# Moving a wait of TensorE from a unit's last product to the second last product of the unit ahead, in the f32 stages of a decoder block

### What is the reference?

```
h = rmsnorm(x, g_mix)
pu, pv, q, k, v, gate_a, gate_b = split(h @ w_in)         # 512,512,512,128,128,1024,1024
y_a = gelu(pu) * (tril(w_s) @ rmsnorm(gelu(pv)) + b_s)    # in chunks of 128 positions
y_b = sliding_window_attention(q, k, v, sinks, rel_bias)  # window 128
merged = sigmoid(gate_a) * (y_a @ w_pa) + sigmoid(gate_b) * (y_b @ w_pb)
x = x + merged @ w_out
up = causal_depthwise_conv3(rmsnorm(x, g_ffn) @ w_up)
gate, val = split(up)
out = rmsnorm(x + (silu(gate) * val) @ w_down, g_final)
```

### Which lines change?

A new semaphore, `s_pace`, is raised by the second last product of every f32 unit of the pairs and of the mixers (in a mixer unit, the third of the four products of its second half). Ahead of each of these units but the first, TensorE waits until `s_pace` counts all the units ahead of it (`pace`). The wait for the last product inside a pair (L924) is gone. What each unit multiplies, and the order of the work on every engine, stay as they were.

```
+        s_pace = sem("unit_nearly_multiplied")
...
+            paced = [0]
+            def pace():
+                if paced[0]:
+                    pe.wait_ge(s_pace, paced[0])
+                paced[0] += 1
...
-            def tile(u, dst, acts, cols, kn=KD, at0=0, ready=None, step=1):
+            def tile(u, dst, acts, cols, kn=KD, at0=0, ready=None, step=1, paces=False):
                 for k in range(kn):
                     ...
                     mm = pe.matmul(dst, w_tile(u, at0 + k), acts[:, k, cols], start=k == 0, stop=k == kn - 1)
+                    if paces and k == kn - 2:
+                        mm.then_inc(s_pace, 1)
                 return mm

             def pair_job(job, u, acts, cols, ready=None, step=1):
                 open_slot(job)
                 for e in range(2):
                     landed(pe, u + e)
-                    if e:
-                        pe.wait_ge(s_unit, u + 1)
+                    pace()
                     tile(u + e, pair_of(job)[:, e, :], acts, cols, ready=None if e else ready,
-                         step=step).then_inc(s_unit, 1)
+                         step=step, paces=True).then_inc(s_unit, 1)
...
                         pe.wait_ge(ready, count)
+                    pace()
                     for e in range(2):
-                        mm = tile(u, pair_of(job)[:, e, :], acts, slice(0, TOK), KA, e * KA)
+                        mm = tile(u, pair_of(job)[:, e, :], acts, slice(0, TOK), KA, e * KA, paces=e == 1)
                     mm.then_inc(s_unit, 1)
```

### What did one profiled run look like?

One profiled execution on the slowest core, in us unless ns is written; L12 is line 12 of the kernel. 1 busy time (PEld: TensorE's weight loads), 2 busy tenths in 40 slices (PEclk: granted clock), 3 DMA queues, 4 the chain that ended last, 5 costly groups with the idle time before them and its releaser, 6 DMA issues.

```text
span 244.8 us, 4243 instructions; the slowest of 8 cores (242.5 to 244.8 us)
## 1 busy us (share of the span) xinstructions
PE 230.3 (94%) x1700; PEld 210.4 (86%) x1700; DVE 116.5 (48%) x284; ACT 83.9 (34%) x181; POOL 3.6 (1%) x13
## 2 busy tenths in 40 slices
PE   8789999999999999999999999999999999999991
PEld 8679887898987899989899898889889888988880
DVE  1198820279810013222556575664444465544753
ACT  2240603323613121000107536444344433436442
POOL 1001010100000000000000000000000000000000
PEclk9999999999999999999999999999999999999998
DMA  7966999999996378999997697978879799840002
GB/s 178 292 242 191 301 323 309 351 333 353 339 343 273 131 252 313 272 274 232 329 335 228 218 309 250 324 269 329 281 248 359 250 293 336 301 181 0 1 0 86
DMA packets 9641, 62.61 MB, mean 256 GB/s; under 512 B 1256, under 2 KB 1549, under 8 KB 2454
## 3 DMA queue, kind: packets, MB, share of 16 engines
q1 hardware_dynamic: 9324, 62.07, 76.0%
q10 hardware_dynamic: 298, 0.27, 0.4%
HBM read 61.81 MB, written 0.54 MB: 255 GB/s over the span
## 4 chain that ended last, share of the span: by engine, by line
PE 90%; DMA 4%; issue 2%; DVE 1%; SPq 1%; ACT 0%; DVEq 0%
PE ps L916 68%; PE aux L899 4%; PE aux L898 4%; PE aux L900 4%; DMA xt<-in_x 4%; PE ps L898 2%; PE ps L899 2%; PE ps L900 2%; PE aux L990 1%; PE aux L1009 1%; PE aux L999 1%; PE ps L1023 1%; PE aux L948 0%; PE aux L1098 0%; ACT yt L598 0%
## 5 line engine op out<-in xcount | busy, mean ns | idle before, releaser
L916 PE MATMUL ps<-h2r,raw 128*128 128x130 f32 x640 | 77.8, 277 | 3.0 <-PE ps L916 0.3
L916 PEld LDWEIGHTS ps<-h2r,raw 128*128 128x128 f32 x640 | 74.4, 190 | 7.0 <-issue 6.3
L916 PE MATMUL ps<-h,raw 128*128 128x130 f32 (+1 forms) x480 | 63.2, 286 | 4.4 <-DVE h L639 2.0
L916 PEld LDWEIGHTS ps<-h,raw 128*128 128x128 f32 x480 | 57.6, 190 | 8.8 <-issue 5.2
L613 DVE TENSOR_TENSOR w_lo<-raw,w_hi 128x1024 fp32r<-128x1024 f32 x26 | 31.6, 1224 | 41.3 <-ACT w_hi L459 41.2
L459 ACT ACTIVATE w_hi<-raw 128x1024 fp32r<-128x1024 f32 x26 | 27.0, 1051 | 8.3 <-DMA raw<-in_weights 8.3
L827 DVE SCALAR_TENSOR_TENSOR conv<-ps,par,conv 128x128 f32<-128x128 f32 x80 | 22.4, 343 | 0.0
L575 ACT ACTIVATE conv<-conv 128x128 f32<-128x128 f32 x22 | 6.8, 310 | 44.7 <-DVE conv L827 44.7
L569 ACT ACTIVATE conv<-ps,par 128x128 f32<-128x128 f32 x40 | 15.9, 448 | 7.3 <-PE ps L916 7.3
L898 PE MATMUL aux<-w_hi,f_lo 128*128 128x512 f32 x44 | 18.1, 412 | 0.0
L899 PE MATMUL aux<-w_lo,f_hi 128*128 128x512 f32 x44 | 17.4, 396 | 0.0
(11 more groups left out here) (147 smaller groups left out, 188.1 us busy)
## 6 DMA issues: line engine op xcount, KB each, us to landing
raw<-in_weights SPq DMA_DIRECT2D x55, 1024.0 KB, 7.3
xt<-in_x SPq DMA_DIRECT2D x2, 516.0 KB, 7.2
raw<-in_weights SPq DMA_DIRECT2D x2, 512.0 KB, 9.0
band<-band_rows SPq DMA_DIRECT2D x1, 1024.0 KB
gfin<-in_g_final SPq DMA_DIRECT2D x1, 512.0 KB, 9.5
out_dram<-outbuf SPq DMA_DIRECT2D x1, 352.0 KB, 2.8
wsT<-in_w_s SPq DMA_DIRECT2D x1, 256.0 KB, 13.2
out_dram<-outbuf ACTq DMA_DIRECT2D x1, 160.0 KB, 2.7
```

Source lines behind the costliest of these rows:

```text
L916: mm = pe.matmul(dst, w_tile(u, at0 + k), acts[:, k, cols], start=k == 0, stop=k == kn - 1)
```

### What were the times without the change?

| | us |
|---|---|
| two runs | 247.51 and 269.49, median 258.5 |
| the profiled execution | 247.21 |
| span of its slowest core (core 4) | 244.8 |
| spans of the other cores | 242.5 to 243.3 |
| PE busy on core 4 | 230.3 (94%) |
| PEld busy on core 4 | 210.4 (86%) |
| DVE / ACT busy on core 4 | 116.5 (48%) / 83.9 (34%) |

### What happened to the run time?

The kernel now needs 2.0% less time.

The changed kernel took **242.57 us** (median of 11 runs, lowest 242.08), the kernel before 247.37 (10 runs beside them, lowest 246.13). The ratio is **0.980, 95% interval 0.977 to 0.983**, 4.2 to 5.7 us less. The forecast was 243.7 in a range of 241.9 to 246.9. So the time lies in the range, but the gain is larger than the 3.5 us of the sum, and the interval doesn't hold 3.5. What the other 1.4 us are had to be found.

A forecast was written before the change was run, and what follows sets the result against it. TensorE, busy 94% of the span, was taken to bound the kernel. Old waits -14.4, new waits +10.9 and extra conditions +0.1 gave -3.5 us with rounding, from 247.2 to 243.7 us; range 241.9 to 246.9.

The forecast's parts named there:

- the 3.5 us of the sum: Whole kernel: old waits -14.4, new waits +10.9, extra conditions +0.1, with rounding 3.5 us less.
- The old wait at 0.38 us, 38 times: Inside the pairs, ahead of the second unit: removing the wait gains 0.38 us each, 14.4 us in all.
- The new wait at 0.16 us: Ahead of f32 units directly behind another: 0.38 less two passes (0.22), so 0.16 us each, +10.9 us in all.
- the number that was set down as its mark: Sign in the weight loads' timeline: f32 units following each other start every 1.95 us, in the mixers too.
- 68 places that cost: Of 83 new waits, 15 are covered by other TensorE work between units; the other 68 cost, +10.9 us.
- Third conditions and increments: First units of pairs, mixer units: third condition shares a wait instruction; 84 increments cost nothing. Rivals: 1.5-3 us, 10%; 0.8-2.2 us, 7%.
- The fourth conditions at o0 and p0: At two units that also wait for merged or h2: one more wait instruction each, 2 x 0.05 = +0.1 us.
- the profiled execution took 247.2 us: Starting time of the kernel before, from which the 3.5 us were taken to forecast 243.7 us.
- The allowance for a core's late start: At the start: core 4 idled 1.96 us for x; a run without such lateness would show 241.9 us.
- the error that the prediction gave its own terms, 0.7 us: Over the 68 waits: 0.01 us of error in each price, 0.7 us together.
- The one of waits that don't bind: Rival at the new waits: semaphore comes soon enough, all 14.4 us are gained, 232.8 us; 8%, mostly for a part.

The follow-up runs named there:

- e4: The changed kernel with the same 83 waits opened by the last product of the unit ahead; 259.10 us, ratio to the kernel before 1.047.
- e2: The changed kernel with its increments but without any of the 83 waits; 231.91 us, ratio to the kernel before 0.938.
- e3: The changed kernel with each wait opened by the third last product, one earlier; 231.74 us, ratio to the kernel before 0.938.
- e6: The changed kernel with the new wait only inside the pairs (38 places), none between pairs or at the mixers; 239.48 us from one execution.
- e7: The kernel before with twelve waits more on TensorE for long-raised semaphores, some six instructions, ahead of the first down product; ratio 0.9943.
- e1: The kernel before, run again unchanged; ratio 0.9987.

### Why was the prediction right, and where it missed?

- **The old wait at 0.38 us, 38 times: right.** A group loses 10.74 - 9.95 = 0.79 us for two, 0.395 each; e4 paid the same again in 68 places. The hundredth above 0.38 makes 0.5 us over 38 waits.
- **The new wait at 0.16 us: right.** Units start every 1.95 us, the number that was set down as its mark, and e2, e3 and e6 give 0.16 to 0.17. The step that had no row of its own, to shift the old latency by two passes, was sound: with four passes the wait vanishes, with none it is whole.
- **68 places that cost: right** (11.0/0.162 in e2), and so is the sum for the stages, which is -3.4 in the two traces and -3.5 over many executions.
- **Third conditions and increments: nothing**, as taken. The fourth conditions at o0 and p0 were mis-sized: 0.05 us each was the length of one wait instruction, and o0's loads start 103.32 - 101.25 = 2.07 us after those of the mixer unit ahead and not 1.95, so 0.12; p0's start 0.11 late. Small, and against the change.
- **The step that failed** is one that the sum never named: "the profiled execution took 247.2 us", less 3.5. The 2.4 us around the span were carried over as a constant. They aren't one: 0.7 us of them in the profiled execution, and 0.8 to 1.0 over many (2.55 and 2.8, less 1.75), were an instruction fetch behind the end of the program, which in the changed kernel is done ahead of it. e7 shows it with nothing else changed, and the landings there tie the times to the fetch. By means over 21 executions of before (e1 and those beside it) and ten of the changed kernel, the gain is 3.5 us of the median core, 0.9 around the span and 0.3 by which the slowest core lies nearer to the median one, 4.7 in all; the 0.3 are within their scatter.
- **The allowance for a core's late start** (down to 241.9) named the wrong cause for most of the lower time. By the same means the slowest core lies 1.1 us above the median core, against 1.4 before; the fetch took three times that difference. That the range holds 242.57 is so in part luck: the error that the prediction gave its own terms, 0.7 us, ends at 243.0.
- **The rivals.** The one of waits that don't bind would have given 232.8; e2 and e3 show that kernel at 232. What it claimed wasn't true of this change, but of the next product ahead it is: a wait on the third last product costs nothing. And the best kernel here is the one without waits, or with that one, 6.2% below before and 4.4% below the change (231.9 to 242.5).

By the Trainium skill, page "Runtime: NRT & Kernel Launch", section "Instruction fetch mechanics", instructions come in 16 KB blocks by the engine's own queue, and a taken branch to a block that isn't there waits for a fetch. The trace agrees on the blocks: the packets of q8 are 16 KB each, and the last stands behind the program's last instruction. Whether it is a branch that asks for it was not seen. Nor is it settled what places the last fetch: e3 and e4 have as many instructions as the changed kernel, and in e3 it came 1 us behind the end again, in e4 not at all, so its place hangs on more than the count. That it left the end in the changed kernel is luck, as far as the runs tell.

### What carries over to other kernels?

Price a wait on a pipelined engine by the distance between starts, with it and without it, never by the gap that the profile shows: 0.14 us of "issue" were 0.39, and a wait of 0.16 showed no gap and no "issue" while the engine looked 97% busy. To hide such a wait, open it by as many passes ahead as its latency is long (here 0.39 us, four passes of 0.112), or ask whether anything needs it: here nothing did. And before a small difference is put down to the stages, set the executions' times beside their spans; what lies around the span isn't constant.

### What did the runs show of the hardware?

- From the pass that opens a wait to the next weight load there are 0.39 us more than from load to load in a stream; each pass in flight takes 0.112 off, and four hide it (1.79, 1.95 and 2.18 us from unit to unit for no wait or four passes ahead, two, and none).
- A matmul's increment in the middle of a stream of passes costs that stream nothing: 18.16 us for 160 passes with 10 increments and with 20.
- A second condition in a wait instruction cost nothing in the changed kernel: the first load behind it starts 0.28 us after the last one ahead with two conditions (mixer units) as with one (p0's second unit). A second wait instruction made that 0.39 at o0 and p0.
- TensorE's instructions come in fetches of 16 KB (13 or 14 inside a span). Where the last one starts behind a core's last instruction, the execution's time goes by its landing (less 0.27 to 0.31 us, in six executions), at a cost of 0.1 us (start 1.2 us behind) to 1.6 us (2.3 behind); six wait instructions that wait for nothing were enough to move it on six of eight cores.
